# Interleaving the first two feed-forward tiles, with VectorE splitting ten of their weight blocks

### Which function is being tuned?

```python
proj = rmsnorm(x, ln1_g) @ w_in                     # [1024, 1536]: pool, recurrent and gate columns
...
h = x + mix @ w_out
n2 = rmsnorm(h, ln2_g)
h = h + (silu(n2 @ w_gate) * (n2 @ w_up)) @ w_down   # w_gate, w_up: [1024, 2816]
return rmsnorm(h, lnf_g)
```

### What was edited?

F tile 0 is computed with seven products too. Tiles 0 and 1 run through the products in turn (M1 of 0, M1 of 1, M2 of 0, and so on), each with chain banks of its own, and M3 in a bank of its own. The turned token tiles 13 and 15 of the numbering of the code (token tiles 5 and 7 of the second norm) go to other bank pairs. For token tiles 4 to 7 only the upper half is copied out of the banks; the sums T1 to T3 and the low parts read the banks themselves. Weight blocks 4 to 13 are split by VectorE, the others still by GpSimd. In the input projection the first passes are in another order. The loads of weight tiles 2 and 3 wait for the last split of tiles 0 and 1.

```diff
-        SECOND = ("M1", "M2", "M6", "M7", "M5", "M4", "M3")
+        FIRST = ("M1", "M2", "M3", "M6", "M7", "M5", "M4")
...
+            return psum[(0, 2, 6)[c] + f] if f < 2 else psum[3 * (f % 2) + c]
...
         def pt_of(n):
-            return psum[6:8]
+            return psum[4:6] if n == TT + 5 else psum[2:4] if n == 2 * TT - 1 else psum[6:8]
...
-                sp_q.wait_ge(r_lo_ok, 4 if f == 2 else entry(f - 2, "M3") + 1)
+                sp_q.wait_ge(r_lo_ok, entry(f - 2, "M4" if f < 4 else "M3") + 1)
...
(GpSimd)
-            for n in range(5, NE):
+            for n in range(14, NE):
                 split_entry(n)
...
(ScalarE)
+            hi_entry(4)
+            copy_m1(0)
+            nT_hi_part(2 * TT - 2)
+            copy_m1(1)
+            nT_hi_part(2 * TT - 1)
             hi_entry(5)
+            t_hi("T2", 0)
+            hi_entry(6)
+            t_hi("T2", 1)
             silu1(0)
...
             t_hi("T3", 0)
             t_hi("T3", 1)
+            silu1(1)
+            hi_entry(7)
             t_hi("T1", 0)
             t_hi("T1", 1)
+            for n in range(8, 12):
+                hi_entry(n)
...
(VectorE)
+            for m in range(TT):
+                add_projection(2 * TT + 2 * m)
+                if m >= 1:
+                    norm_rsqrt(NB + 2 + m, TT + m - 1, TT + m)
+                    normalise(TT + m - 1)
+                add_projection(2 * TT + 2 * m + 1)
+                if 2 <= m < 6:
+                    nT_lo_b(m - 2)
+                if m >= 6:
+                    t_first(m - 6)
+                second_variance(m)
+                if m >= 6:
+                    t_second(m - 6)
+                if m == 6:
+                    nT_lo_c(4)
+                if m in (2, 4):
+                    weight_sums(m // 4, ("S1",))
+                if m in (3, 5):
+                    weight_sums(m // 5, ("S4",))
+            norm_rsqrt(NB + 2 + TT, 2 * TT - 1, 2 * TT)
+            normalise(2 * TT - 1)
+            split_entry(4)
+            nT_lo_c(5)
+            t_first(2)
+            t_second(2)
+            nT_lo_c(6)
+            t4_sum(0)
+            t_first(3)
+            t_second(3)
+            nT_lo_c(7)
+            split_entry(5)
+            t4_sum(1)
+            split_entry(6)
...
+            t_lo("T2", 0)
+            t_lo("T2", 1)
+            split_entry(7)
+            split_entry(8)
+            t_lo("T3", 0)
+            t_lo("T3", 1)
+            split_entry(9)
+            t_lo("T1", 0)
+            second_sum(0)
+            split_entry(10)
+            t_lo("T1", 1)
+            second_sum(1)
+            split_entry(11)
...
(TensorE, input projection)
-                    pe.matmul(pj[u % 4][:], hi_[:, k], n_lo, start=(n == 0), stop=False)
-                    pe.matmul(pj[u % 4][:], lo_[:, k], n_hi, start=False, stop=False)
-                    ins = pe.matmul(pj[u % 4][:], hi_[:, k], n_hi, start=False, stop=(n == KT - 1))
+                    pe.matmul(bank, hi_[:, k], n_hi, start=(n == 0), stop=False)
+                    if not late:
+                        pe.matmul(bank, lo_[:, k], n_hi, start=False, stop=False)
+                    if c == 0:
+                        pe.wait_ge(n_lo_ok, x_count(i, k))
+                    ins = pe.matmul(bank, hi_[:, k], n_lo, start=False, stop=(not late and n == KT - 1))
...
(TensorE, gate and up)
+                    if pr == "M3":
+                        pe.wait_ge(op_evac, 4 * TT)
+                        pe.wait_ge(nlo_c_ok, 4)
...
+                if pr == "M7":
+                    pe.wait_ge(u2_ok, f + 1)
...
+            gate_up_product(0, "M1")
+            transposes(2 * TT - 2, xs2)
+            gate_up_product(1, "M1")
+            transposes(2 * TT - 1, xs2)
+            for pr in FIRST[1:]:
+                for f in range(2):
+                    gate_up_product(f, pr)
```

More of the change, by code:

```diff
@@ L106, in hymba_pool_rglru_block @@
         wo_hi[2] = wo_hi[0]
-        wo_lo3 = [at("wo_lo3_0", 192.25, [P, 2, 512], F32R), at("wo_lo3_1", 108, [P, 2, 512], F32R)]
+        wo_lo3 = at("wo_lo3", 192.25, [P, 2, 512], F32R)
+        wo_lo3_end = [at(f"wo_lo3_end{k}", 66 + 8 * k, [P, 512], F32R) for k in range(2)]
         y0_lo = at("y0_lo", 152.25, [P, GT, S], F32R)
@@ L416, in chain_bank, with closes, t_count, raw_count @@
         def chain_bank(f, c):
-            return psum[(4 if f == 1 else 3 * (f % 2)) + c]
+            return psum[(0, 2, 6)[c] + f] if f < 2 else psum[3 * (f % 2) + c]
         def product_bank(f, pr):
-            return psum[M7_BANK] if f == 1 and pr in ("M7", "M4") else chain_bank(f, CHAIN[pr])
+            return psum[4 + f] if f < 2 and pr == "M3" else chain_bank(f, CHAIN[pr])
         def opens(f, pr):
-            return pr in OPENS or (f == 1 and pr == "M7")
+            return pr in OPENS or (f < 2 and pr == "M3")
+        def closes(f, pr):
+            return pr in ("M2", "M4", "M3") or (f < 2 and pr == "M5")
+        T_ORDER = [("T1", 0), ("T3", 0), ("T2", 0), ("T1", 1), ("T3", 1), ("T2", 1), ("T1", 2), ("T3", 2), ("T2", 2),
+                   ("T4", 0), ("T1", 3), ("T3", 3), ("T2", 3), ("T4", 1)]
+        def t_count(name, i):
+            return T_ORDER.index((name, i)) + 1
+        def raw_count(m, b):
+            return 2 * m + b + 1 if m < 4 else 8 + m - 3
+        def norm_hi_count(m, b):
+            return 2 * TT + 2 * m + b + 1 if m < 4 else 2 * TT + 8 + m - 3
         NSTEP = 7 * NP
@@ L734, in _ @@
                     add_lru_squares(3)
-            for m in range(TT):
-                if m == 6:
-                    split_entry(4)
+            for m in range(4):
                 nT_lo_a(m)
-                if 1 <= m <= 4:
+                if m >= 1:
                     split_entry(m - 1)
-            for n in range(5, NE):
+            split_entry(3)
+            for n in range(14, NE):
                 split_entry(n)
@@ L770, in nT_hi_part @@
                 for b in range(2):
+                    if n >= TT + 4 and b == 0:
+                        continue
                     act.wait_ge(xT_ok, 2 * n + b + 1)
@@ L814, in _ @@
             norm_sqrt(2, *BATCHES[1])
-            for t in range(4):
+            for t in range(3):
                 x_squares(t)
-            norm_sqrt(3, *BATCHES[2])
             act.wait_ge(vT_ok, 1)
             act.copy(vec[:, 0:NROWS], psum[3][:, 0:NROWS]).then_inc(vec_ok, 1)
-            for k in range(KT):
+            x_hi(1, 0)
+            x_hi(1, 1)
+            x_squares(3)
+            norm_sqrt(3, *BATCHES[2])
+            for k in range(2, KT):
                 x_hi(1, k)
@@ L1005, in hi_entry @@
                     act.wait_ge(wsum_ok, wsum_count(f, name))
-                else:
[L1007 to L1012, removed]
+                elif f == 1 and name in ("A11", "A12"):
+                    act.wait_ge(gate_1_in, 16)
+                else:
+                    act.wait_ge(gu_in[f % 2], gu_count(f))
                 if n < 4:
@@ L1049, in second_half_squares @@
                                accum_out=ssq[:, TT + m:TT + m + 1]).then_inc(sq_ok, 1)
[L1051 to L1055, removed]
+            for m in range(TT):
+                first_half_squares(m)
                 if m >= 2:
                     nT_hi_part(TT + m - 2)
-                if m < TT:
-                    second_half_squares(m)
-                    norm_sqrt(NB + 3 + m, TT + m, TT + m + 1)
+                second_half_squares(m)
+                norm_sqrt(NB + 3 + m, TT + m, TT + m + 1)
                 if 3 <= m <= 6:
@@ L1157, in split_dn @@
                 act.copy(d_hi[s % STEPS][:], dn[D_BLOCK[pr], k][:]).then_inc(d_hi_ok, 1)
-            for f in range(1, FT):
-                for pr in products(f):
+            for f in range(2, FT):
+                for pr in PRODUCTS:
                     n = entry(f, pr)
-                    if pr == "M1" and f >= 2:
+                    if pr == "M1":
                         copy_m1(f)
-                    if pr == "M2":
+                    if pr == ("M5" if f == 2 else "M2"):
                         silu1(f)
-                    if 8 < n + RING < NE:
+                    if n + RING < NE:
                         hi_entry(n + RING)
@@ L1627, in t4_sums, with bank_of, t_first @@
[L1627 to L1632, removed]
+            def bank_of(m, b):
+                return pt_of(TT + m)[b][:].rearrange("p (k n) -> p k n", k=KH)
+            def t_first(i):
+                m = 4 + i
+                dve.wait_ge(xT_ok, 2 * (TT + m) + 1)
+                dve.wait_ge(nlo_a_ok, i + 1)
+                dve.tensor_tensor(raw[0][:, :, cols(i)], bank_of(m, 0), raw[0][:, :, cols(i)], ALU.subtract).then_inc(t_ok, 1)
+                dve.wait_ge(raw_ok, raw_count(m, 1))
+                dve.tensor_tensor(raw[0][:, :, cols(m)], raw[1][:, :, cols(m)], bank_of(m, 0), ALU.subtract).then_inc(t_ok, 1)
@@ new lines, in t_second, with nT_lo_c @@
+            def t_second(i):
+                m = 4 + i
```

(149 more changed lines are left out.)

253 lines of the change are left out of this document (82 added, 171 removed).

### What does the profiler show before the change?

How to read it: one execution, slowest core, us unless ns; L and a number is a source line. 1 busy time by engine, 2 the same in 40 slices (tenths; PEclk the granted TensorE clock), 3 DMA queues, 4 the chain that set the end, 5 groups by cost and what they waited for, 6 DMA issues and landing times.

```text
span 894.5 us, 11037 instructions
## 1 busy us (share of the span) xinstructions
PE 882.7 (99%) x3980; PEld 725.7 (81%) x3980; DVE 613.7 (69%) x848; ACT 396.1 (44%) x654; POOL 273.6 (31%) x209
## 2 busy tenths in 40 slices
PE   7999999999999999999999999999999999999997
PEld 6877788888888888888888888888888888888886
DVE  5778996655679856556565664656638975787667
ACT  6689733533565323332233332333234444454456
POOL 0000032733345655545554555555540000000000
PEclk9999999999999999999999999999999999999999
DMA  9033011132020423223232332413239933333324
GB/s 322 9 96 93 24 48 48 47 118 71 1 72 0 150 75 130 83 95 136 88 130 74 102 130 69 156 56 121 95 107 377 398 104 96 95 96 99 101 83 188
DMA packets 94318, 98.01 MB, mean 110 GB/s; under 512 B 5764, under 2 KB 63672, under 8 KB 94264
## 3 DMA queue, kind: packets, MB, share of 16 engines
q1 hardware_dynamic: 83736, 78.16, 26.1%
q10 hardware_dynamic: 10528, 19.15, 7.1%
HBM read 70.81 MB, written 24.38 MB: 106 GB/s over the span
## 4 chain that ended last, share of the span: by engine, by line
PE 98%; DVE 1%; DMA 0%; ACT 0%; issue 0%; DVEq 0%; ACTq 0%
PE bank L2112 23%; PE bank L2113 23%; PE bank L2114 23%; PE bank L2000 5%; PE bank L2002 5%; PE bank L2001 5%; PE bank L1944 3%; PE bank L1945 3%; PE bank L1946 3%; PE bank L2021 1%; PE bank L1978 1%; PE bank L1957 1%; DMA h<-in_x 0%; PE bank L1966 0%; DVE nT_lo L1308 0%
## 5 line engine op out<-in xcount | busy, mean ns | idle before, releaser
L723 POOL TENSOR_TENSOR r_lo<-gu_raw,r_hi 128x512 fp32r<-128x512 f32 x84 | 115.7, 1378 | 83.4 <-ACT r_hi L1023 83.3
L723 POOL TENSOR_TENSOR r_lo<-wsum_S,r_hi 128x512 fp32r<-128x512 f32 x63 | 98.1, 1558 | 109.6 <-ACT r_hi L1023 109.6
L2112 PE MATMUL bank<-T_hi,r_lo 128*128 128x512 f32 x336 | 130.8, 389 | 0.0
L2114 PE MATMUL bank<-T_hi,r_hi 128*128 128x512 f32 x336 | 130.7, 389 | 0.0
L2113 PE MATMUL bank<-T_lo,r_hi 128*128 128x512 f32 x336 | 130.7, 389 | 0.0
L2113 PE MATMUL bank<-d_lo,h_hi 128*128 128x512 f32 (+1 forms) x312 | 120.5, 386 | 0.0
L2114 PE MATMUL bank<-d_hi,h_hi 128*128 128x512 f32 (+1 forms) x312 | 120.5, 386 | 0.0
L2112 PE MATMUL bank<-d_hi,h_lo 128*128 128x512 f32 (+1 forms) x312 | 120.5, 386 | 0.0
L1023 ACT CAST r_hi<-gu_raw 128x512 fp32r<-128x512 f32 x84 | 52.2, 621 | 143.6 <-PE bank L2114 143.6
L2112 PE MATMUL bank<-nT_hi,r_lo 128*128 128x512 f32 x252 | 98.0, 389 | 0.0
L2113 PE MATMUL bank<-nT_lo,r_hi 128*128 128x512 f32 x252 | 98.0, 389 | 0.0
(11 more groups left out here) (247 smaller groups left out, 1637.5 us busy)
## 6 DMA issues: line engine op xcount, KB each, us to landing
h_raw<-hid_ops ACTq DMA_DIRECT2D x72, 256.0 KB, 2.6
gu_raw<-in_w_ffn_gate SPq DMA_DIRECT2D x22, 512.0 KB, 3.7
gu_raw<-in_w_ffn_up SPq DMA_DIRECT2D x22, 512.0 KB, 4.8
hid_ops<-hid SPq DMA_DIRECT2D x44, 256.0 KB, 2.3
dn<-in_w_ffn_down SPq DMA_DIRECT2D x44, 256.0 KB, 9.8
hid_ops<-hsum_S SPq DMA_DIRECT2D x33, 256.0 KB, 2.6
w_raw<-in_w_in SPq DMA_DIRECT2D x11, 512.0 KB, 4.5
h<-in_x SPq DMA_DIRECT2D x8, 512.0 KB, 6.6
```

Of the source, the lines that this page charges most:

```text
L723: pool.tensor_tensor(lo_of(n)[:], a_block(f, name), f32(hi_of(n)[:]), ALU.subtract)\
L2112: pe.matmul(bank, s_lo, m_hi, start=(opens and j == 0), stop=False, skip_group_check=True)
L2114: ins = pe.matmul(bank, s_hi, m_hi, start=False, stop=(closes and j == n - 1), skip_group_check=True)
```

### How long did it take before?

| what | us |
|---|---|
| time, median of 3 (896.26 to 896.93) | 896.91 |
| profiled execution, its own time | 896.3 |
| span of the profile | 894.5 |
| TensorE busy (matmul) | 882.7 |
| VectorE busy | 613.7 |
| ScalarE busy | 396.1 |
| GpSimd busy | 273.6 |

### Did it help?

Change in run time: +0.18%.

The changed kernel took 897.93 us (median of 20, 897.52 to 899.63) against 896.84 us of the kernel before (median of 20). The ratio is 1.0018, with a 95% interval of 1.0012 to 1.0024: it is slower by 1.1 us. The forecast was 896.2 us. The profiled execution took 897.83 us, with a span of 896.0 us.

What follows compares the result with a forecast made beforehand. TensorE was taken to bound the kernel, its matmuls following without a gap where the change acts. The terms -2.73 - 0.4 + 2.4 gave about -0.7 us, so 896.2 us, range 894.3 to 898.2.

Steps and rivals of the forecast that it cites:

- a saved block product: Feed-forward tile 0 on TensorE: seven products in place of eight take one block product of twelve matmuls away, -2.73 us.
- the first projections: Input projection: the new order hides the 0.25 us wait for the low part and a little more, counted as 0.4 us.
- waits of TensorE for VectorE: Tile 0: about 2.2 us of TensorE idle at M7, 2.4 us with the wait at M3.
- The chain to M7 of tile 0: Second sum waits for block 8's high part near 275.4, then about 5.3 us of VectorE passes, to 280.7; TensorE ready near 278.5.
- M3 was put at 267.7: After the last normalise, about 7.2 us of passes precede M3's low part; M3 starts near 267.7, TensorE could at 267.5.
- I count nothing: Weight tile 2's loads start some 25 us later, near 287, and land about 2 us before use: no cost.
- its way to the slower side: Weight tile 2's load or its splits come late and tile 2's first products wait, some 3 us more: 899.2 us.

### Why was the prediction wrong?

The forecast was 896.2 us, 0.7 us faster; the kernel became 1.1 us slower, and 897.93 us lies inside the range of 894.3 to 898.2. The sum named a saved block product (-2.73 us), the first projections (-0.4 us), and waits of TensorE for VectorE (+2.4 us).

**The main cause.** VectorE's queue, run in order, became the pace of the first three feed-forward tiles, and TensorE lost more to waits for its sums than the saved product was worth. M7 cannot start until the second sum, by VectorE, has read its bank, and M4 not until the third sum has. The losses were 2.12 us at M7 of tile 0, 1.91 us at M4 of tile 2 and 0.38 us at M3 of tile 0 (which waits for low parts by VectorE), 4.41 us against 2.72 us. The traces show just this difference, +1.69 us from the first feed-forward matmul to the last. Against the sum, M7 and M3 cost 2.50 us where 2.4 was forecast; the 1.91 us at M4 of tile 2 stood nowhere in it, and it is what turned a gain into a loss. With VectorE's order changed at both places and half of the weights of tiles 2 and 3 loaded earlier, the three places lost only 0.65 us more than in the kernel before, and the kernel took 894.05 us against 896.89 us before.

**The saved product: right.** A product takes 2.72 us in the spacing of the starts, and the kernel without the long waits gained 2.07 us in the feed-forward part.

**The projections: right in kind, undersized.** Forecast was 0.4 us; the new order alone in the kernel before shortened the stretch up to the first feed-forward matmul by 0.64 us and the time by 1.0 us (895.92 against 896.89 us, ratio 0.9981 to 0.9999). So the feed-forward part alone was a loss of about 1.7 us, of which the projections gave 0.6 us back.

**The chain to M7 of tile 0: right.** It was put at 280.7 behind a second sum that must wait for ScalarE's high part of block 8 and then for five passes; the second sum was finished near 280.7 and M7 started at 280.82. (The prediction counts four splits ahead of that sum where the edit has five; its time is worked out from block 8 on, so the miscount did not enter.) M3 was put at 267.7 and started at 267.79. With the second sums moved ahead of one split and one pass for a low part of T1, M7 waited 0.15 in place of 1.86 us; with six of the ten splits given back to GpSimd it had no wait left, and the kernel took 895.80 us. The splits on VectorE therefore were not free, although the GpSimd splits, while they ran, made the passes for the low parts of T beside them slower (three in 4.58 us).

**The step that failed: "I count nothing" for what comes after.** The prediction let the effect end with tile 1: it asked only whether the weights of tile 2, loaded later, would land in time, and put them about 2 us ahead of use. The load started at 287.10, as forecast (31 us later than before rather than 25), and it did come in time for TensorE: M1 and M6 of tile 2 did not wait. What the prediction left out is VectorE's queue in tile 2. In the changed kernel VectorE stood 3.76 us at the second sum of tile 2, which needs M6, while three elementwise products of tiles 0 and 1 (activated gate times up), whose inputs were ready, waited behind it; then these and five more passes ran ahead of the third sum, three of them stretched from 0.68 to 1.77 or 1.78 us beside GpSimd's splits. (An estimate from these rows: without that stretch, 3.3 us in all, M4 would not have waited either; no run shows this.) The third sum came at 311.91, and M4 waited 1.73 us. With the three products put ahead of that second sum, and nothing else changed, the wait was gone and the part from the first feed-forward matmul to the last matmul 2.01 us shorter. The prediction had the late load as its way to the slower side, with 3 us. The trace of the changed kernel does not show it as the cause: VectorE stood 0.92 us for these weights, until 292.21, but it made this up and then stood the 3.76 us for TensorE. The load came to count only when both orders had been changed. A chain ought to have been followed until TensorE's and VectorE's distance was again what it had been before, here to the end of tile 2.

**How the pieces hang together.** Taking one wait away gave a part of it to the next: with the second sums of tiles 0 and 1 early, M4 of tile 2 waited 2.16 us; with both orders M7 and M4 of tile 2 were some 0.8 us late each, and the feed-forward part was only 0.17 us better than before. There VectorE idled 2.15 us for the load. With the gate halves of the weights of tiles 2 and 3 loaded early this idle time fell to 0.53 us and the rest of the waits was gone, although four passes beside GpSimd's splits still took 1.78 us. One stretched pass fewer stood ahead of the third sum of tile 2 then, so the late load is shown as the last link for M7; for M4 it may have been that pass.

VectorE stood 3.76 us at one sum with three ready passes behind it. The Trainium skill, page "PSUM — Partial Sum Buffer", section "Engine vs sequencer instructions", says that the queues of ScalarE, VectorE and GpSimd are strictly first in, first out. The trace agrees.

VectorE's passes with two inputs in SBUF, the memory on the chip, took up to 1.78 us when they started during a GpSimd split and 0.68 or 0.69 us without one. The Trainium skill, page "SBUF — State Buffer", section "SBUF: two separate sides", says that VectorE and GpSimd share a pair of ports that the first to start holds for its whole instruction, and that a VectorE pass with two SBUF inputs needs it. The trace agrees.

### What carries over to other kernels?

When a change takes work off the engine that bounds the kernel, the engines that feed it have the same work in less time: follow their queues past the changed stage, until the distance between producer and consumer is what it was before. In an in-order queue look for a pass that waits long with ready work behind it, for moving it adds no work, and for a load whose buffer is released later than before, and read its slack from the first engine that uses it, not from the last. And after removing one wait look at the next one: here 2.07 of the 2.72 us of the saved product appeared, but only when three had been dealt with.

### What was not expected of the hardware?

The granted clock of TensorE over an execution, as a share of its full 2.4 GHz, was 0.998 or 0.999 in all 48 executions of the kernel before that were timed beside the experiments, but the changed kernel had seven of 20 executions at 0.997, with a median of 899.28 us, against 897.84 us for the eleven at 0.999. The kernels with the three elementwise products moved (one wait of 1.90 us) and with the second sums moved (one of 2.16 us) had such executions too, at 0.996 or 0.997, seven and four of 11; those with both orders (longest wait 0.68 us), with six splits on GpSimd (1.74 us), with the early gate halves and with the projection order alone had none. The median of 896.63 us with the three elementwise products moved is one of these executions; its four at 0.998 or 0.999 took 895.45 to 896.10 us. The granted clock does not sort all of them: one execution of the changed kernel at 0.998 took 899.24 us, and two at 0.998 with the second sums moved took 897.55 and 898.12 us, where the other five at 0.998 or 0.999 took 895.97 to 896.84 us. None of the profiled executions caught the clock below full speed in the feed-forward part, so where in an execution it falls, and whether those waits bring it about, stays open.
